# A transformer-style block on eight cores: staggered opening LayerNorm, earlier w_o, copied halo, earlier taps, reordered last LayerNorm

### What is the reference?

```python
h = _layernorm(x) * (1.0 + scale1) + shift1
z = jnp.einsum("bsd,de->bse", h, w_in[l]) + b_in[l]           # d = 1024, e = 7 * 1024
a_val, a_gate, b_gb, b_gc, b_x, g_a, g_b = jnp.split(z, split_idx, axis=-1)
u = a_val * jax.nn.sigmoid(a_gate)
u = _causal_depthwise_conv(u, conv_a_w[l]) + conv_a_b[l]      # 31 taps
u = jax.nn.silu(_layernorm(u, ln_a_g[l], ln_a_b[l]))
y_a = jnp.einsum("bsc,cd->bsd", u, w_a_out[l]) + b_a_out[l]
v = b_gb * _causal_depthwise_conv(b_gc * b_x, conv_b_w[l])    # 3 taps
y_b = jnp.einsum("bsc,cd->bsd", v, w_b_out[l])
merged = jax.nn.sigmoid(g_a) * y_a + jax.nn.sigmoid(g_b) * y_b
out = jnp.einsum("bsd,de->bse", merged, w_o[l]) + b_o[l]
x = _layernorm(DEEPNORM_ALPHA * x + (1.0 + gate1) * out, ln1_g[l], ln1_b[l])
h = _layernorm(x) * (1.0 + scale2) + shift2
f = jnp.square(jax.nn.relu(jnp.einsum("bsd,df->bsf", h, w_up[l]) + b_up[l]))      # 4096 wide
out = jnp.einsum("bsf,fd->bsd", f, w_down[l]) + b_down[l]
x = _layernorm(DEEPNORM_ALPHA * x + (1.0 + gate2) * out, ln2_g[l], ln2_b[l])
```

### What does the change do?

- The opening: the identity matrix is made before the weight loads are issued; a tile's transposes are issued one step after its normalization; a full tile is evacuated by one ScalarE and one VectorE operation instead of eight; part 2 of the modulation is issued at GLU step 4 instead of 1.
- Block 1 no longer normalizes or projects its halo: the last 32 tokens of u and p of block 0 are kept and copied.
- The tap matrices are built two channel groups ahead, and half of the gate branch's evacuations go from ScalarE to VectorE while the convolution's LayerNorm runs.
- w_o is loaded at steps 2 and 5 of block 1's gate branch and scaled at steps 11 and 14; the projection starts at merge step 2 instead of 4. The transposes of the second LayerNorm come later after their input.
- The up projection has four relu buffers instead of two. The last LayerNorm of a tile is finished ahead of the next tile's residual, and the last tile of a block in two halves.

```diff
--- before.py
+++ after.py
...
+    halo = [sb(OFF_TQ + 1280 + i * 512, [128, KC, R, HALO // R], BF16, "halo") for i in range(2)]
+    r_halo = [newres("halo%d" % i, OFF_TQ + 1280 + i * 512, 512) for i in range(2)]
...
+        if mod is None and npart == 128:
+            ka = KC - n_dve
+            act.op(lambda e: e.activation(dview(dst, slice(0, ka)), psa[:, 0:ka, :], AF.Identity), reads=[bank_res[ba]], writes=[rdst[0]])
+            if n_dve:
+                dve.op(lambda e: e.tensor_copy(dview(dst, slice(ka, KC)), psb[:, ka:KC, :]), reads=[bank_res[bb]], writes=[rdst[1]])
+            return
...
+        tiles = ([(HALO, 0, halo_view)] if b == 0 else []) + [(128, 1 + t, tile_view(t)) for t in range(NT)]
...
-                  [OFF_WT + i * 2048 for i in range(5)], True, 3)
+    P1 = p1_setup(0, x_ring(0, [OFF_TMP + 12288] + [OFF_P + i * 4096 for i in range(4)] + [OFF_UR + i * 4096 for i in range(4)]),
+                  [OFF_WT + i * 2048 for i in range(5)], True, 2)
+    identf = sb(OFF_TMP, [128, 128], F32, "identf")
+    r_identf = newres("identf", OFF_TMP, 512)
+    pool.op(lambda e: e.memset(identf, 1.0), writes=[r_identf])
+    pool.op(lambda e: e.affine_select(out=identf, in_=identf, pattern=[[-1, 128]], compare_op=ALU.is_equal,
+                                      fill=0.0, base=0, channel_multiplier=1), reads=[r_identf], writes=[r_identf])
...
-        P1["stats"](i)
-        P1["root"](i)
-        if i >= 1:
+    for i in range(11):
+        if i < 9:
+            P1["stats"](i)
+            P1["root"](i)
+        if 1 <= i < 10:
             P1["norm"](i - 1)
-            P1["trans"](i - 1)
-        if i == 6:
-            dve.op(lambda e: e.tensor_copy(cactb, cact.unsqueeze(2).broadcast_to([128, 8, 128])), reads=[r_cact], writes=[r_cactb])
-            dve.op(lambda e: e.tensor_copy(cmask, cst_f), reads=[r_cstf], writes=[r_cmask])
-    P1["norm"](8)
-    P1["trans"](8)
+        if i >= 2:
+            P1["trans"](i - 2)
...
+            r0_, r1_ = CH[c]
+            if b == 0:
+                c0, n = r0_ * PW, (r1_ - r0_) * PW
+
+                def cols(t, kc):
+                    return t[:, kc, c0:c0 + n]
+
+                def view(ap):
+                    return ap[:, 0:n]
+            else:
+                n = (r1_ - r0_) * NPH
+
+                def cols(t, kc):
+                    return t[:, kc, :].rearrange("p (r n) -> p r n", n=PW)[:, r0_:r1_, PW - NPH:PW]
+
+                def view(ap):
+                    return ap[:, 0:n].rearrange("p (r n) -> p r n", n=NPH)
+            rd = hT_reads(r0_, r1_, b == 0)
...
+        def keep_halo(i, t, rt):
+            dve.op(lambda e: e.tensor_copy(halo[i], t.rearrange("p k (r n) -> p k r n", n=PW)[:, :, :, NPH:PW]),
+                   reads=[x_ for y_ in rt for x_ in y_], writes=[r_halo[i]])
+
+        def put_halo(i, t, rt):
+            dve.op(lambda e: e.tensor_copy(t.rearrange("p k (r n) -> p k r n", n=PW)[:, :, :, 0:PW - NPH], halo[i]),
+                   reads=[r_halo[i]], writes=[x_ for y_ in rt for x_ in y_])
+
+        if b > 0:
+            put_halo(0, u, r_u)
...
+                            build_dg3(0)
+                            build_dg3(1)
...
-        build_dg3(0)
+        if b + 1 < NB:
+            keep_halo(1, p, r_p)
...
-                if j + 1 < 8:
-                    build_dg3(j + 1)
...
+                    bcol = PV_BIN + 16 + j
+                    if s == 0 or nn >= 18:
+                        act.op(lambda e: e.activation(sg[k], bank_ap[bi], AF.Identity, bias=pvec[:, bcol:bcol + 1], scale=1.0),
+                               reads=[bank_res[bi], r_pvec], writes=[r_sg[k]])
+                    else:
+                        dve.op(lambda e: e.tensor_scalar(sg[k], bank_ap[bi], pvec[:, bcol:bcol + 1], None, ALU.add),
+                               reads=[bank_res[bi], r_pvec], writes=[r_sg[k]])
...
+                    if s == NS - 1 and j + 2 < 8:
+                        build_dg3(j + 2)
...
+        rr_offs = [OFF_WT + 8192, OFF_WT + 9216, OFF_TAB, OFF_TAB + 1024]
...
+            if not split:
+                ln_affine_dve(x1[t], 128, sl5[t], r_x1[t], bc[:, 0:1024], bc[:, 1024:2048])
+                return
+            for h in range(2):
+                hs = slice(h * 512, (h + 1) * 512)
+                ln_affine_dve(x1[t][:, hs], 128, sl5[t], r_x1[t], bc[:, hs], bc[:, 1024 + h * 512:1536 + h * 512])
+                out_events.append(sp.dma(drows(y, b, t)[:, hs], x1[t][:, hs], own("yh%d" % h), reads=[r_x1[t]]))
...
-            if gq == 1:
+            if gq == 2:
...
+            if t > 0:
+                e2(t - 1)
+                e3(t - 1)
             resid(1, t)
-            tail(t)
+            e1(t)
         for q_ in range(3):
             ws_release(tl[q_][2])
-        for t in range(NT, NT + 3):
-            tail(t)
+        e2(NT - 1, True)
...
-        elif n == 1:
+        elif n == 4:
...
+        if n == 5:
+            side["ring"] = x_ring(1, [OFF_CB + i * 4096 for i in range(6)])
+            for i in range(4):
+                side["ring"][1](i)
...
+    def scale_wo(h):
+        wt, wr = wo[h]
+        pool.op(lambda e: e.tensor_tensor(wt, wt, g1b[:, h * 512:(h + 1) * 512].unsqueeze(1).broadcast_to([128, 8, 512]), ALU.mult),
+                reads=[wr, r_g1], writes=[wr])
+
+    def gb1_side(n):
+        if n in (2, 5):
+            h = n // 4
             off = OFF_CB + h * 8192
             t_, r_ = sb(off, [128, 8, 512], BF16, "wo"), newres("wo%d" % h, off, 8192)
             dma_group(pool, [(t_, wsrc(w_o, 0, h * 512))], own("wo%d" % h), writes=[r_])
             wo.append((t_, r_))
+        elif n in (11, 14):
+            scale_wo(n // 14)
...
-        plan.add(0, scale_wo, 0)
-        plan.add(0, scale_wo, 1)
-        p3_plan(pp, 4, 3, (1, 2, 4, 5, 6))
+        p3_plan(pp, 2, 3, (1, 2, 4, 5, 7))
...
-    p3_plan(H2[1], 4, 6, (2, 4, 6, 8, 10))
+    p3_plan(H2[1], 4, 6, (2, 4, 7, 9, 13))
...
```

More of the change, by code:

```diff
@@ L347, in mkslots @@
         for i in range(n):
[L348 to L351, removed]
+            off = base_off + i * 64
+            t_ = sb(off, [128, 16], F32, "slot")
+            out.append(dict(st=t_[:, 0:12].rearrange("p (a b) -> p a b", a=2), mv=t_[:, 12:14], sd=t_[:, 14:15], nm=t_[:, 15:16],
+                            res=newres("stslot", off, 64)))
         return out
     sl1 = mkslots(4, OFF_TQ)
-    slA = mkslots(4, OFF_TQ + 640)
-    slB = mkslots(4, OFF_TQ + 1280)
-    sl5 = mkslots(8, OFF_TQ + 1920)
+    slA = mkslots(4, OFF_TQ + 256)
+    slB = mkslots(4, OFF_TQ + 512)
+    sl5 = mkslots(8, OFF_TQ + 768)
+    halo = [sb(OFF_TQ + 1280 + i * 512, [128, KC, R, HALO // R], BF16, "halo") for i in range(2)]
+    r_halo = [newres("halo%d" % i, OFF_TQ + 1280 + i * 512, 512) for i in range(2)]
     wb_ap = [sb(W0 + i * 8192, [128, 8, 512], BF16, "wb") for i in range(NWB)]
@@ L552, in drows, with x_ring, slot, load @@
         return a[b * TB:(b + 1) * TB].rearrange("(n r) d -> r n d", r=R)[t]
-    def p1_setup(b, xt_offs, xn_offs, raw, n_dve):
+    def x_ring(b, offs):
+        slots = [None] * len(offs)
+        tiles = ([(HALO, xs[b * TB:b * TB + HALO, :])] if b == 0 else []) + [(128, xrows(b, t)) for t in range(NT)]
+        def slot(i):
+            k = i % len(offs)
+            if slots[k] is None:
+                slots[k] = (sb(offs[k], [128, D], F32, "xt"), newres("xt%d" % k, offs[k], 4096))
+            return slots[k]
+        def load(i):
+            npart, src = tiles[i]
+            t, r = slot(i)
+            sp.dma(t[:npart, :], src, own("xt%d_%d" % (b, i % len(offs))), writes=[r])
+        return slot, load
+    def p1_setup(b, ring, xn_offs, raw, n_dve):
         hT = sb(OFF_H[b], [128, KC, TW], BF16, "hT")
@@ L558, in p1_setup @@
         r_hT = [(_g[2 * t], _g[2 * t + 1]) for t in range(NT + 1)]
-        nxt, nxn = len(xt_offs), len(xn_offs)
-        xt = [sb(o_, [128, D], F32, "xt") for o_ in xt_offs]
-        r_xt = [newres("xt%d" % i, o_, 4096) for i, o_ in enumerate(xt_offs)]
+        slot, load = ring
+        nxn = len(xn_offs)
         xn = [sb(o_, [128, D], BF16, "xn") for o_ in xn_offs]
@@ L569, in tile_view @@
             return lambda dst, kc: dst[:, kc, t * PW + PW - NPH:(t + 1) * PW]
[L571 to L575, removed]
+        tiles = ([(HALO, 0, halo_view)] if b == 0 else []) + [(128, 1 + t, tile_view(t)) for t in range(NT)]
         def stats(i):
-            ln_stats_a(xt[i % nxt], tiles[i][0], sl1[i % 4], r_xt[i % nxt])
+            t, r = slot(i)
+            ln_stats_a(t, tiles[i][0], sl1[i % 4], r)
         def root(i):
@@ L585, in norm @@
             sl = sl1[i % 4]
+            t, r = slot(i)
             ln_recip(npart, sl, nmr=False)
-            dve.op(lambda e: e.tensor_scalar(xn[i % nxn][:npart, :], xt[i % nxt][:npart, :], sl["mv"][:npart, 0:1], sl["sd"][:npart, 0:1],
+            dve.op(lambda e: e.tensor_scalar(xn[i % nxn][:npart, :], t[:npart, :], sl["mv"][:npart, 0:1], sl["sd"][:npart, 0:1],
```

(86 more changed lines are left out.)

3 lines of the change are left out of this document (removed).

### What does the profiler show before the change?

One profiled execution on the slowest core, in us unless ns is written; L12 is line 12 of the kernel. 1 busy time (PEld: TensorE's weight loads), 2 busy tenths in 40 slices (PEclk: granted clock), 3 DMA queues, 4 the chain that ended last, 5 costly groups with the idle time before them and its releaser, 6 DMA issues.

```text
span 1256.0 us, 19161 instructions; the slowest of 8 cores (1247.2 to 1256.0 us)
## 1 busy us (share of the span) xinstructions
PE 1131.5 (90%) x6520; PEld 584.8 (47%) x6520; DVE 659.9 (53%) x1122; ACT 443.5 (35%) x801; POOL 178.2 (14%) x143
## 2 busy tenths in 40 slices
PE   0389999899999999989599989998999999999995
PEld 0245777344445677644243444443444444444442
DVE  4533675635663266573277876877405582220548
ACT  2331334753443234583154563444500023430000
POOL 3001010111100000101722111111050010005100
PEclk9999999899999999989699999999999999999998
DMA  9997956979645652388356555453865369744602
GB/s 215 149 159 109 145 70 90 166 131 194 95 68 81 109 84 36 50 132 159 53 103 125 118 133 103 105 114 69 217 114 87 68 160 223 120 68 67 97 22 117
DMA packets 151543, 142.07 MB, mean 113 GB/s; under 512 B 37844, under 2 KB 140500, under 8 KB 151192
## 3 DMA queue, kind: packets, MB, share of 16 engines
q0 software_dynamic: 104144, 86.65, 48.8%
q1 hardware_dynamic: 47304, 54.21, 15.1%
HBM read 202.17 MB, written 16.78 MB: 174 GB/s over the span
## 4 chain that ended last, share of the span: by engine, by line
PE 67%; DVE 13%; DMA 6%; issue 6%; ACT 5%; POOL 2%; SPq 1%; DVEq 0%; ACTq 0%; POOLq 0%
PE bank L161 65%; DVE st L482 3%; DMA wb<-w_up 2%; PE bank L513 2%; DMA wo<-w_o 2%; ACT nb L878 1%; POOL wo L1187 1%; ACT h2n L646 1%; DVE x L497 1%; DVE x1r L497 1%; ACT L985 1%; DVE x L625 1%; DMA bstage<-bc 1%; DVE cbuf L870 1%; SPq L138 1%
## 5 line engine op out<-in xcount | busy, mean ns | idle before, releaser
L161 PE MATMUL bank<-hT,wb 128*128 128x396 bf16 (+2 forms) x2304 | 423.2, 338 | 7.9 <-ACT hT L724 5.7
L161 PEld LDWEIGHTS bank<-hT,wb 128*128 128x128 bf16 x2304 | 225.7, 98 | 180.6 <-issue 16.5
L161 PE MATMUL bank<-h2T,wb 128*128 128x512 bf16 x1024 | 225.7, 380 | 5.1 <-DVE h2T L525 2.8
L161 PE MATMUL bank<-wb,fT 128*128 128x512 bf16 x1024 | 221.3, 379 | 1.0 <-ACT rr L1038 1.0
L161 PEld LDWEIGHTS bank<-h2T,wb 128*128 128x128 bf16 x1024 | 99.9, 98 | 125.5 <-issue 8.5
L161 PEld LDWEIGHTS bank<-wb,fT 128*128 128x128 bf16 x1024 | 100.2, 98 | 122.0 <-issue 1.5
L1040 DVE TENSOR_TENSOR fT<-rr 128x512 bf16<-128x512 bf16 x128 | 62.9, 502 | 112.6 <-ACT rr L1038 111.6
L1038 ACT ACTIVATE rr<-bank,pvec 128x512 bf16<-128x512 f32 x128 | 85.7, 684 | 100.5 <-PE bank L161 87.0
L487 ACT ACTIVATE sd<-mv,eps 128x1 f32<-128x1 f32 (+1 forms) x66 | 18.6, 291 | 266.7 <-DVE mv L484 204.2
L138 POOL DMA_DIRECT2D wb<-w_in x38 | 33.9, 900 | 392.6 <-PE bank L161 371.7
L1058 DVE TENSOR_TENSOR gt<-bank,g2b 128x512 f32<-128x512 f32 x32 | 21.8, 681 | 121.1 <-PE bank L161 121.1
(11 more groups left out here) (95 smaller groups left out, 1129.0 us busy)
## 6 DMA issues: line engine op xcount, KB each, us to landing
wb<-w_in POOLq DMA_DIRECT2D x18, 1024.0 KB, 14.0
wb<-w_up POOLq DMA_DIRECT2D x16, 1024.0 KB, 11.8
wb<-w_down POOLq DMA_DIRECT2D x16, 1024.0 KB, 8.3
wada<-w_ada POOLq DMA_DIRECT2D x12, 1024.0 KB, 21.3
wb<-w_in POOLq DMA_DIRECT2D x20, 512.0 KB, 7.7
xt<-xs SPq DMA_DIRECT2D x16, 512.0 KB, 9.0
x<-xs SPq DMA_DIRECT2D x16, 512.0 KB, 6.4
x1d<-x SPq DMA_DIRECT2D x16, 512.0 KB, 3.9
```

Source lines behind the costliest of these rows:

```text
L161: inst = pe.h.matmul(out, lhsT, rhs, start=self.first, stop=last)
```

### How fast was the old version?

| | |
|---|---|
| median of 3 runs | 1259.67 us (1258.81 to 1260.68) |
| profiled execution, its own time | 1257.03 us |
| its span | 1256.0 us, the slowest of 8 cores (1247.2 to 1256.0 us) |
| TensorE busy (PE) | 1131.5 us, 90% |
| VectorE busy (DVE) | 659.9 us, 53% |
| ScalarE busy (ACT) | 443.5 us, 35% |
| GpSimd busy (POOL) | 178.2 us, 14% |

### What did the forecast say?

The prediction took TensorE to set the pace, the gain being nearly all its idle time removed: 18 + 9 + 13 + 3 + 9 + 2 = 54 us, less a little for replacement waits, giving 1207 us (range 1193 to 1224).

### What happened to the run time?

The kernel now needs 2.8% less time.

The changed kernel took 1223.96 us (median of 4 runs, 1222.52 to 1225.18) against 1259.67 us for the kernel before (median of 3 runs). The ratio is 0.9716 (95% interval 0.9697 to 0.9735): 2.84% faster, or 36 us. Some executions of any of these kernels fall into a slower state of the chip, in which a die is granted a lower clock (one of the kernel before took 1434.62 us); they are left out here and in the experiments. The prediction was 1207 us; the time lies at the upper edge of its range (1193 to 1224 us), and two thirds of the forecast gain came.

The account below looks back on a forecast made before the run.

Parts of the forecast that it names:

- Scaling w_o a stage sooner: Block 1's w_o: two waits of 15.8 us go, plus 3 us for the low granted clock around them: 18 us.
- building the taps sooner: Tap matrices of the gate branch: TensorE waits 10.8 us for them, of which 9 go.
- the second LayerNorm: Its transposes wait 17.1 us for h2n in twelve pieces; issuing them later hides about 13 us.
- the opening: Before the first GLU matmul at 66.4 us: LayerNorm chain some 15 us sooner, but weights limit the gain to 9 us.
- the DMA would set the limit: Opening: first matmuls' weights land behind a saturated queue, so matmuls can't begin much before 57 us.
- The last LayerNorm's order: Kernel's end: two earlier tiles' affines leave the 13.9 us tail; 2 us gained.
- The backlog: Last LayerNorm: each tile waits for its square root in a DVE loop barely keeping pace, giving most gain back.
- The halo of block 1: Block 1: 32 of 1056 columns leave 256 matmul sets: 3 us.
- The named way to a slower kernel: VectorE limits TensorE in both blocks, GpSimd scaling delays weight loads: about 1266 us; slower by over 0.2%: chance 0.03.

### Why was the prediction right and wrong?

The kernel became 36 us faster where 53 us were forecast. The waits that the prediction wanted gone did go, and they gave more than forecast. The step that failed is a cost put at nothing. Scaling w_o a stage sooner was counted as 18 us of pure gain, because load and scaling would run inside the previous stage, and building the taps sooner as 9 of the 10.8 us that TensorE waited for them. Instead TensorE met two new waits in the gate branch, which cost 33.9 us together. With the scaling left out (a test: the multiplication by the gate is missing there) and a third buffer where ScalarE had two, both are gone, and the kernel took 1191.02 us, some 69 us less than before.

- **Main cause of the shortfall, first half: scaling w_o a stage sooner (forecast 18 us) stopped VectorE.** The prediction took the old wait of 15.8 us for the scaled w_o and the slow matmuls after it as gained. The scaling runs 15.91 us on GpSimd. At its old place VectorE had little to do (3.0 us of work in the 20 us from 600 to 620 us); at the new place it runs beside VectorE's normalization, and one VectorE multiplication took 16.45 us where its siblings take 1.22. TensorE waited 13.3 us for the evacuation queued behind it. With the scaling left out and all else as changed, the kernel took 1206.48 us, 16.6 us less, and no VectorE instruction was held. The Trainium skill (SBUF — State Buffer, "Who interferes with whom") states that a VectorE instruction with two SBUF inputs contends with a GpSimd instruction that reads SBUF. The same page of the Trainium skill ("Summary: rules for kernel authors") has the second of the two to issue block until the first finishes. The 16.45 us agree: by the records the multiplication starts 0.56 us after the scaling starts and ends 1.10 us after the scaling ends.
- **The earlier load of w_o also crowded the small DMAs.** While it runs, the 64 KB DMAs that bring the normalized convolution output from its buffers (nb) to its place (u) landed after 10.1 us in the median, with the scaling as without it; with load and scaling put back to the next stage, after 2.8 us, and TensorE's wait behind them in block 1 fell from 8.9 to 2.2 us. That whole part put back, with its old start of the projection, made the kernel only 10 us slower, and of these about as much is accounted for by waits of the second LayerNorm, whose old lags came back with it. By this account the early load and scaling alone gained about nothing; they weren't run alone.
- **Main cause, second half: behind the taps (forecast 9 us) lay another limit.** The old wait of 10.8 us for the tap matrices did vanish. But ScalarE writes the normalized output to one of two buffers and must wait until eight DMAs have read it. The wait for the taps had given those DMAs their time. Without it, TensorE waited 6.3 us in block 0 and 8.9 us in block 1 for ScalarE. With the taps put back TensorE's waits behind ScalarE fell from 15.5 to 1.4 us, those for the taps came back with 11.0 us, and the kernel took 1225.01 us, the same; with the taps as changed and a third buffer it took 1205.56 us, 17.3 us less. The prediction's step "10.8 us, of which 9 go" asked who releases the wait, and not who would be next.
- **The two losses add.** Without the scaling and with the third buffer the kernel took 1191.02 us, 33.9 us less than as changed, where the single gains sum to 33.9 us.
- **Right: the second LayerNorm (forecast 13 us).** TensorE's waits for its output (h2n) fell from 17.1 to 0.9 us and the one of 2.8 us for the transposed tile (h2T) went. The term was undersized by some 6 us.
- **Right: the opening (forecast 9 us).** The first GLU matmul starts 10.1 us sooner, at 56.3 instead of 66.4 us. The LayerNorm tiles are ready well before (their last transpose starts at 36.3 us); what now ends the opening is the landing of the w_ada weights: the chain shows one of their DMAs ending 44.45 us after its issue, at 49.1 us, and the modulation made from them takes until 56.1 us. That the DMA would set the limit was right, but it was first the modulation's weights. Those of the first matmuls, which the prediction named, came less than a microsecond ahead of the matmuls: the first piece landed at 55.4 us.
- **The last LayerNorm's order (forecast 2 us) gained nothing.** The backlog that the prediction saw is real: VectorE takes 5.95 us per tile against some 5.2 us of matmuls and is 5.8 us behind at the last tile. With the old order put back the kernel took 1222.97 us, no different, though its end after the last matmul is 1.7 us shorter on every core. The two halves of the last tile brought a wait of their own: both count as one resource, so the second half waits for the store of the first, 7.6 us in block 0 and 2.0 us in block 1.
- **The halo of block 1 (forecast 3 us)** wasn't tried alone. Block 1's GLU and B branch, where it acts, became 3.3 us shorter.
- **The named way to a slower kernel was half right.** It had VectorE become what TensorE waits for because of its extra evacuations, and the scaling on GpSimd delay the weight loads queued behind it. The scaling did harm, but by stopping VectorE. VectorE's extra evacuations were no trouble: with the scaling out and the third buffer in, no wait in that stage is over 0.7 us.

The account closes when it is read by stages. The lengths below are taken from the starts of TensorE's matmuls in the traces before and after, as medians over the eight cores, in us. A GLU ends with the first matmul of the convolution, the B branch with the last of them, the gate branch with the last matmul of the taps, a merge with the last product with v, an up projection with the first matmul of the down projection.

| Stretch | before | after | change | forecast |
|---|---|---|---|---|
| up to the first GLU matmul | 66.3 | 56.0 | -10.3 | -9 |
| block 0: GLU | 70.6 | 69.2 | -1.4 | |
| block 0: B and gate branch | 134.0 | 135.4 | +1.4 | half of -9 |
| block 0: merge | 107.1 | 107.2 | +0.1 | |
| block 1: GLU and B branch | 127.0 | 123.7 | -3.3 | -3 |
| block 1: gate branch | 66.5 | 84.0 | +17.5 | half of -9 |
| block 1: merge | 161.6 | 134.4 | -27.2 | -18 and part of -13 |
| block 0: up projection | 166.2 | 152.3 | -13.9 | rest of -13 |
| the other projections | 338.2 | 337.1 | -1.1 | |
| after the last matmul | 15.0 | 16.7 | +1.7 | -2 |

These changes sum to 36 us. Where the waits were taken away, 41 us were gained in block 1's merge and block 0's up projection, against 31 forecast; the loss sits in the gate branches. With the scaling left out and the third buffer in, block 0's B and gate branch take 128.4 us and block 1's gate branch 60.8 us, 5.6 and 5.7 us less than before the change: the 9 us forecast for the taps were there, behind the next limit. What the four relu buffers gave isn't shown; TensorE waited 1.0 us for relu before and 3.4 us after.

The reading that was missed stood in the trace before the change. The scaling ran there while VectorE had little to do (timeline of GpSimd, and the engines' busy time from 600 to 620 us, in the order PE, PEld, DVE, ACT, POOL, then the granted clock, the share of the DMA engines and GB/s):

```profile
597.28 15.90 POOL L1187 TENSOR_TENSOR wo<-wo,g1b 128x4096 bf16<-128x4096 bf16 x2 [17.99 <-DMA wo<-w_o]
...
600.00:620.00 20.00, 10.14 (x29) 3.61 (x30) 2.98 (x5) 0.64 (x1) 15.28 (x4) 0.56 0.05 8
```

A little later GpSimd adds a bias twice in a row, and VectorE runs beside it (timeline of the kernel before, 628 to 635 us):

```profile
629.22 4.22 POOL L614 TENSOR_TENSOR x<-x,bob 128x1024 f32<-128x1024 f32 x2
629.40 1.49 DVE L482 BATCH_NORM_STATS2 st<-x 128x6 f32<-128x512 f32 x2
...
631.16 0.75 DVE L998 SCALAR_TENSOR_TENSOR tb<-bank,pvec,sg 128x512 f32<-128x512 f32 x1
632.02 1.99 DVE L1001 TENSOR_TENSOR merged<-tb,tb 128x512 bf16<-128x512 f32 x1
```

The statistics (one SBUF input) and the product with a PSUM input run at their usual length. The sum of two SBUF tiles takes 1.99 us instead of 0.69 and ends 0.6 us after GpSimd does. It was cheap there, because a bias takes 2.1 us; the scaling takes 15.91.

### What carries over to other kernels?

Before a long GpSimd operation is moved off the critical path, look at what VectorE runs at the new place: here a product of two SBUF tiles stopped until it was over, and everything queued on VectorE stopped with it. Keep it where VectorE is idle or reads from PSUM, or leave it in short pieces (the pieces weren't tried here). When a wait is taken away, ask which slower rotation it was hiding: here two buffers whose DMAs took longer than the steps between their uses, worth 17 us and cured by a third buffer. In a forecast, write down for each moved piece what it will run beside, and for each wait taken away the next one.

### What did the runs show of the hardware?

- VectorE stayed blocked over two GpSimd instructions in a row: 16.45, 16.97 and 16.40 us in three kernels, for instructions that take 1.22, 1.22 and 0.55 us elsewhere, against 15.9 us for both GpSimd operations together. It did not get in between them.
- After a wait of 8.9 us, TensorE's next eight matmuls of 512 columns took 3.57 us, where the same group takes 1.89 us at other times: nearly the ratio of the two clock levels, 1.2 and 2.4 GHz. The granted clock was 0.76 over 540 to 560 us. A stall costs more than its own length, and the gains of 16.6 and 17.3 us are larger than the waits of 13.3 and 15.2 us that they removed.
